# Score matmuls over all 128 rows: one zero-padded K transpose per KV head

## The chip, the cores and the metric

One Trainium2 chip, all 8 cores. Each core runs the same program on its own data: one prompt stream of 4096 positions and two sample streams of 16 positions. The time is device microseconds of the slowest core.

## The reference, cut to what matters

One encoder layer: a SwiGLU feed-forward, a mixer, and a second feed-forward, each between RMS norms. The mixer has one input projection and two branches, windowed attention with 16 query heads on 2 KV heads of width 64, and a gated MLP over 128 positions.

```
h = rms_norm(x); q, k, v, u, gv, ga, gb = split(h @ w_in)
s = q . k * 64**-0.5 + bias          # per head; bias from a T5 table; key window = 2 earlier chunks of 64 + own
p = softmax(concat(s, sink))[..., :-1];  attn = p . v
vn = layer_norm(gelu(gv));  gm = gelu(u) * (w_s . vn + b_s)
x = x + rms_norm((sigmoid(ga) * (attn @ w_ba) + sigmoid(gb) * (gm @ w_bg)) @ w_o)
```

## The kernel before, in words

The prompt of a core is cut into eight tiles of 512 positions; the sample rows are a ninth tile of 64 rows. Every tile goes through three phases, F1 (first feed-forward), M (mixer) and F2. A fixed schedule interleaves the tiles: F1 of the sample, of tile 0 and of tile 1, then M of tile 0, M of the sample, F2 of tile 0, and from tile 1 on M(n), F1(n+1), F2(n). Weights come as f32 and are converted once, by 8 concurrent DMAs from POOL, into a bf16 scratch `wsc` in device memory; every phase then streams them again in 512 KB pieces into a ring of six slots, issued from SP. All engines run in the order written; `emit` keeps for each cell of memory who wrote and read it last and puts semaphore waits ahead of an instruction.

The mixer first forms K transposed (`kT`: row = KV head x 64 + channel, column = position; 128 columns of the tile before, then 512 new), copied out of PSUM by ACT, V (`Vaug`) and Q transposed (`qT`). `qT` holds eight column groups; in group c the rows 0 to 63 are head c, which uses KV head 0, and the rows 64 to 127 are head 8+c, which uses KV head 1. Next come four `gv` units (gelu, layer-norm statistics), and then the attention steps.

Attention of a tile is 16 groups, 4 query blocks of 128 positions x 4 sets of 4 heads. Step S of a group (`att_scores`) does, for each of two key blocks, three matmuls of 512 columns into one PSUM bank: K.Q over the 64 rows of the KV head, then two matmuls with the identity as stationary operand that add the bias (a high and a low bf16 part). ACT then takes the exponential into `PT`. Step P (`att_pv`) has eight matmuls of 65 columns into PSUM bank 4, and DVE normalises out of that bank. Step T (`att_tr`), after every fourth group, transposes the result, and ACT copies it. The order on PE is S(0), S(1), P(0), S(2), P(1), ... After each step one filler is emitted while there are any: eight `u_chunk` (a projection of eight 512-column matmuls, copied out by DVE) and, after every second one, `gv_unit_b(tt)`: on ACT the layer-norm affine into the one buffer `tmpA` (below: the affine), and on POOL (on DVE in tile 0 and the sample) a multiply `tmpA<-tmpA,lngb` and an add `bufD<-tmpA,lnbb`. So the affine tt+1 on ACT waits until the add tt has released `tmpA`, and the exponentials that come behind it on ACT wait with it.

The step order as the code writes it:

```
for i in range(ng):
    steps.append(("S", i))
    if i >= 1:
        steps.append(("P", i - 1))
        if (i - 1) % 4 == 3:
            steps.append(("X", None))      # a filler alone
            steps.append(("T", (i - 1) // 4))
```

After the last T, ACT runs eight gelu, the squares of the next phase's norm and the first sigmoids, and the gate projections on PE wait for those. Line 1080 is the helper that records every instruction of PE, ACT and DVE, so most rows of the profile carry it; POOL's have lines of their own (L815 the multiply, L825 the add).

Of the kernel before, what the change touches and what calls it, by code (L numbers as in the profile page):

```python
# [9 lines left out]
F32 = mybir.dt.float32  # L10
BF16 = mybir.dt.bfloat16
# [4 lines left out]
D = 1024  # L16
# [140 lines left out]
def build_program():  # L157
# [41 lines left out]
    ACT = Eng("ACT", tr)  # L199
    DVE = Eng("DVE", tr)  # L200
# [4 lines left out]
    def ds(key):  # L205
        if key not in dsem:
            dsem[key] = DmaSem(key)
        return dsem[key]

    with ExitStack() as es:  # L210
        def sb(name, shape, dt):
            return es.enter_context(nc.sbuf_tensor(name, list(shape), dt))

        ps = es.enter_context(nc.psum_tensor("ps", [128, 4096], F32))
# [8 lines left out]
        esink = sb("esink", [128, 16], F32)  # L223
        wsT = sb("wsT", [128, 4, 128], BF16)
        wsTs = sb("wsTs", [64, 4, 16], BF16)
        kTc = sb("kTc", [128, 2, 128], BF16)
        Vc = sb("Vc", [128, 2, 2, 65], BF16)
        biasHL = sb("biasHL", [128, 2, 2, 16, 128], BF16)
        biasSHL = sb("biasSHL", [64, 2, 16, 16], BF16)
# [2 lines left out]
        hTs = [sb("hT0", [128, 8, TT], BF16), sb("hT1", [128, 8, TT], BF16)]  # L232
        hbuf = sb("hbuf", [128, 4, D], BF16)
        ring = sb("ring", [128, NSLOT, 2048], BF16)
        kT = sb("kT", [128, 640], BF16)
        kTs = sb("kTs", [128, 64], BF16)
        Vaug = sb("Vaug", [128, 5, 2, 65], BF16)
        Vnew = sb("Vnew", [64, 2, 65], BF16)
        kvst = sb("kvst", [128, 256], F32)
# [22 lines left out]
        sgt = sb("sgt", [128, 2, 512], F32)  # L262
        tmpA = sb("tmpA", [128, D], F32)
        tmpB = sb("tmpB", [128, D], F32)
        junk = tmpB[:].bitcast(BF16)[:, 0:D]
        tmpB2 = sb("tmpB2", [128, D], F32)
        gvst = sb("gvst", [64, D], F32)
        ssq = sb("ssq", [128, 4], F32)
        rstd = sb("rstd", [128, 4], F32)
# [9 lines left out]
        qT = sgaT = bufA  # L279
# [4 lines left out]
        def bank(b):  # L284
            return ps[:, b * 512:(b + 1) * 512]
# [4 lines left out]
        def pcell(b, q0=0, q1=4):  # L290
            return [("ps", b)]
# [82 lines left out]
        for i in range(NPIECE):  # L374
            for (d_ap, s_ap) in conv_aps(i):
                k = nconv % NCONV
                nconv += 1
                ev = POOL.emit(lambda e, d_ap=d_ap, s_ap=s_ap: e.dma_start(out=d_ap, in_=s_ap),  # L378
                               writes=[("convsem", k)], dma=ds("conv%d" % k))
# [26 lines left out]
        def late_init():  # L406
            PE.emit(lambda e: e.matmul(out=ps[0:16, 0:384], lhsT=tbl_sb[:], rhs=oh_sb[:], start=True, stop=True),
                    reads=["tbl_sb", "oh_sb"] + XR, writes=pcell(0))
# [3 lines left out]
            for kind in range(2):  # L412
# [4 lines left out]
                        reads=["tsc"], writes=cells, dma=ds("bias%d" % kind))  # L417
                for cc in range(4):
                    PE.emit(lambda e: e.matmul(out=bank(cc), lhsT=jsb[:, 0:128],
                                               rhs=brt[:, cc * 512:(cc + 1) * 512], start=True, stop=True),  # L420
                            reads=cells + ["jsb"] + XR, writes=pcell(cc))
# [4 lines left out]
                             reads=pcell(cc) + [("bias", kind)], writes=[("bias", kind)])  # L426
            PE.emit(lambda e: e.matmul(out=bank(4)[0:64, 0:256].rearrange("p (h q) -> p h q", h=16), lhsT=jsb[:, 128:192],
                                       rhs=brt[:, 0:2048].rearrange("p (h q) -> p h q", h=16)[:, :, 0:16], start=True, stop=True),
                    reads=[("bufE", c_) for c_ in range(8)] + ["jsb"] + XR, writes=pcell(4))
            DVE.emit(lambda e: e.tensor_copy(out=biasSHL[:, 0, :, :].rearrange("p h q -> p (h q)"), in_=bank(4)[0:64, 0:256]),  # L430
                     reads=pcell(4), writes=[("biasS", 0), ("biasS", 32)])
            DVE.emit(lambda e: e.tensor_tensor(out=biasSHL[:, 1, :, :].rearrange("p h q -> p (h q)"), in0=bank(4)[0:64, 0:256],
                                               in1=biasSHL[:, 0, :, :].rearrange("p h q -> p (h q)"), op=ALU.subtract),
                     reads=pcell(4) + [("biasS", 0)], writes=[("biasS", 0), ("biasS", 32)])
# [5 lines left out]
            for g in range(4):  # L440
                PE.emit(lambda e, g=g: e.transpose(out=ps[:, 512 + g * 128:512 + (g + 1) * 128], in_=ws_sb[:, g, :],
                                                   identity=identf[:]),
                        reads=["ws_sb", "identf"] + XR, writes=[("ps", 1)])
            DVE.emit(lambda e: e.tensor_copy(out=wsT[:].rearrange("p g i -> p (g i)"), in_=bank(1)),
                     reads=pcell(1), writes=["wsT"])
            DVE.emit(lambda e: e.tensor_copy(out=wsTs[0:16, :, :], in_=wsTs_f[0:16, :, :]), reads=["wsTs_f0"], writes=["wsTs0"])
            DVE.emit(lambda e: e.tensor_copy(out=wsTs[32:48, :, :], in_=wsTs_f[32:48, :, :]), reads=["wsTs_f32"], writes=["wsTs32"])
            for s in range(2):
                PE.emit(lambda e, s=s: e.transpose(out=ps[:, 1024 + s * 128:1024 + (s + 1) * 128], in_=ck_sb[:, s, :],
                                                   identity=identf[:]),  # L450
                        reads=["ck_sb", "identf"] + XR, writes=[("ps", 2)])
            DVE.emit(lambda e: e.tensor_copy(out=kTc[:].rearrange("p s k -> p (s k)"), in_=ps[:, 1024:1280]),
                     reads=[("ps", 2)], writes=["kTc"])
            DVE.emit(lambda e: e.memset(Vc[:, :, :, 64:65], 1.0), writes=["Vc1"])
            DVE.emit(lambda e: e.tensor_copy(out=Vc[:, :, :, 0:64],
                                             in_=cv_sb[:].rearrange("p s (k d) -> p s k d", k=2)),
                     reads=["cv_sb"] + XR, writes=["Vc"])
# [161 lines left out]
        def mixer(tl, hi, hooks):  # L619
# [7 lines left out]
            skv = next_piece("kv")  # L627
            fm_group(skv, 0, hT, 0, NC, hc)
            if samp:
                ACT.emit(lambda e: e.copy(out=kTs[:, 0:64], in_=bank(0)[:, 0:64]), reads=pcell(0), writes=["kTs"])  # L630
            else:
                ACT.emit(lambda e: e.copy(out=kT[:, 128:640], in_=bank(0)), reads=pcell(0),
                         writes=[("kT", b_) for b_ in range(1, 5)])
            for tt in range(tl.ntt):
                b = 1 + tt % 3
                tm_group(skv, hT, tt, P, b, 0, hc, pcell(b))
                src = bank(b)[:P, 0:256]
                if samp:
                    ACT.emit(lambda e: e.copy(out=Vnew[:, :, 0:64], in_=src[:, 128:256].rearrange("p (k d) -> p k d", k=2)),
                             reads=pcell(b), writes=["Vnew"])  # L640
                    ACT.emit(lambda e: e.copy(out=kvst[0:64, :], in_=src), reads=pcell(b), writes=["kvst"])
                    for s_ in range(2):
                        POOL.emit(lambda e: e.dma_start(out=nks[16 * s_:16 * s_ + 16, :], in_=kvst[32 * s_:32 * s_ + 16, 0:128]),
                                  reads=["kvst"], dma=ds("o_nks%d" % s_))
                        POOL.emit(lambda e: e.dma_start(out=nvs[16 * s_:16 * s_ + 16, :], in_=kvst[32 * s_:32 * s_ + 16, 128:256]),
                                  reads=["kvst"], dma=ds("o_nvs%d" % s_))
                else:
                    ACT.emit(lambda e: e.copy(out=Vaug[:, 1 + tt, :, 0:64], in_=src[:, 128:256].rearrange("p (k d) -> p k d", k=2)),
                             reads=pcell(b), writes=[("V", 1 + tt)])
# [4 lines left out]
            for j in range(4):  # L654
                sq_ = next_piece("q")
                for lc in range(2):
                    c = 2 * j + lc
                    b = c % 4
                    fm_group(sq_, lc, hT, b, NC, hc)
                    ACT.emit(lambda e: e.mul(out=qT[:, c, 0:NC], in_=bank(b)[:, 0:NC], mul=0.125),  # L660
                             reads=pcell(b), writes=[("abc", c)])
# [9 lines left out]
            def att_scores(gi_):  # L671
                ui, grp = gi_ // 4, gi_ % 4
                s_, jq = units[ui]
                k = grp // 2
                c0 = (grp % 2) * 4
                h0 = k * 8 + c0
                gpar = gi_ % 2
                if samp:
                    c_lo = 32 * s_
                    rhs_q = qT[k * 64:(k + 1) * 64, c0:c0 + 4, c_lo:c_lo + 16]  # L680
                    blocks = [dict(lhsT=kTc[k * 64:(k + 1) * 64, s_, :], M=128, p0=0, pn=128,
                                   idl=identb[:, :], bh=biasHL[:, 0, 0, h0:h0 + 4, 0:16], bl=biasHL[:, 1, 0, h0:h0 + 4, 0:16],
                                   v=Vc[:, s_, k, :], rd=["kTc", ("bias", 0)], vr=["Vc", "Vc1"]),
                              dict(lhsT=kTs[k * 64:(k + 1) * 64, 0:64], M=64, p0=c_lo, pn=16,
                                   idl=identb[c_lo:c_lo + 16, 0:64], bh=biasSHL[c_lo:c_lo + 16, 0, h0:h0 + 4, :],
                                   bl=biasSHL[c_lo:c_lo + 16, 1, h0:h0 + 4, :], v=Vnew[c_lo:c_lo + 16, k, :],
                                   rd=["kTs", ("biasS", c_lo)], vr=["Vnew", "Vnew1"])]
                else:
                    rhs_q = qT[k * 64:(k + 1) * 64, c0:c0 + 4, jq * 128:(jq + 1) * 128]
                    blocks = []  # L690
                    for kind, blk in ((0, jq), (1, jq + 1)):
                        if kind == 0 and tl.first and jq == 0:
                            continue
                        blocks.append(dict(lhsT=kT[k * 64:(k + 1) * 64, blk * 128:(blk + 1) * 128], M=128,
                                           p0=0, pn=128, idl=identb[:, :], bh=biasHL[:, 0, kind, h0:h0 + 4, :],
                                           bl=biasHL[:, 1, kind, h0:h0 + 4, :], v=Vaug[:, blk, k, :],
                                           rd=[("kT", blk), ("bias", kind)], vr=[("V", blk), "Vaug1"]))
                ginfo[gi_] = (blocks, gpar, h0, ui)
                for bi, bk in enumerate(blocks):
                    b = gpar * 2 + bi  # L700
                    p0, pn = bk["p0"], bk["pn"]
                    def sfn(e):
                        o = bank(b)[0:bk["M"], 0:NQ].rearrange("p (g q) -> p g q", g=4)
                        e.matmul(out=o, lhsT=bk["lhsT"], rhs=rhs_q, start=True, stop=False)
                        e.matmul(out=o, lhsT=bk["idl"], rhs=bk["bh"], start=False, stop=False)
                        return e.matmul(out=o, lhsT=bk["idl"], rhs=bk["bl"], start=False, stop=True)
                    PE.emit(sfn, reads=[("abc", c) for c in range(c0, c0 + 4)] + bk["rd"] + ["identb"], writes=pcell(b))
                    ACT.emit(lambda e: e.activation(
                        out=PT[p0:p0 + pn, gpar, bi, :, 0:Q],
                        in_=bank(b)[p0:p0 + pn, 0:NQ].rearrange("p (g q) -> p g q", g=4),  # L710
                        func=AF.Exp), reads=pcell(b), writes=[("PT", gpar, bi)])
# [51 lines left out]
            def tbsel(tt):  # L763
                if tt == 0:
                    return tmpB, ["tmpB"]
                if tt == 1:
                    return tmpB2, ["tmpB2"]
                return hbuf32[:, (tt - 2) * 1024:(tt - 1) * 1024], [("hbuf", 2 * (tt - 2)), ("hbuf", 2 * (tt - 2) + 1)]

            def gv_unit(tt):  # L770
# [112 lines left out]
            if samp:  # L883
                DVE.emit(lambda e: e.memset(bufE[:], 0.0), writes=[("bufE", c_) for c_ in range(8)])
            if not samp and not tl.last:
                DVE.emit(lambda e: e.tensor_copy(out=kT[:, 0:128], in_=kT[:, 512:640]), reads=[("kT", 4)], writes=[("kT", 0)])
                DVE.emit(lambda e: e.tensor_copy(out=Vaug[:, 0, :, 0:64], in_=Vaug[:, 4, :, 0:64]), reads=[("V", 4)], writes=[("V", 0)])
            AT_cells = [("abc", 8 + c_) for c_ in range(8)]

# [30 lines left out]
            for j in range(4):  # L920
# [6 lines left out]
                for lc in range(2):  # L927
# [3 lines left out]
                             reads=pcell(2 + c % 2), writes=[("abc", c)])  # L931
# [3 lines left out]
                for lc in range(2):  # L935
# [3 lines left out]
                             reads=pcell(4 + c % 2), writes=[("abc", 16 + c)])  # L939
            mT = bufD.rearrange("p a b -> p (a b)").rearrange("p (c t) -> p c t", c=8)  # L940
            gm_cells = [("bufE", c) for c in range(8)]
            for j in range(4):
                sa_ = next_piece("ba")
                sb_ = next_piece("bg")
                for lc in range(2):
# [7 lines left out]
                    else:  # L953
                        t1, t2, c1, c2 = sgt[:, 0, 0:NC], sgt[:, 1, 0:NC], ("sgt", 0), ("sgt", 1)
                    DVE.emit(lambda e: e.tensor_tensor(out=t1, in0=bank(bA)[:, 0:NC], in1=sgaT[:, oc, 0:NC], op=ALU.mult),
                             reads=pcell(bA) + [("abc", oc)], writes=[c1])
                    DVE.emit(lambda e: e.tensor_tensor(out=t2, in0=bank(bB)[:, 0:NC], in1=sgbT[:, oc, 0:NC], op=ALU.mult),
                             reads=pcell(bB) + [("abc", 16 + oc)], writes=[c2])
                    EW.emit(lambda e: e.tensor_tensor(out=mT[:, oc, 0:NC], in0=t1, in1=t2, op=ALU.add),  # L959
                            reads=[c1, c2], writes=[("bufD", t_) for t_ in range(4)])  # L960
            hooks[2]()
            for j in range(4):
                s_o = next_piece("o")
                half, j2 = j // 2, j % 2
                for tt in range(tl.ntt):
                    b = tt * 2 + half
# [196 lines left out]
```

How the kernel before makes its waits and increments, by code:

```python
                def call(*a, **kw):  # L1076
                    if self._pending is not None and kw.get("accum_out") is not None:
                        self._e.wait_ge(*self._pending)
                        self._pending = None
                    res = real(*a, **kw)
                    if self._pending is not None:
                        res._wait_ge(*self._pending)
                        self._pending = None
                    return res
# [3 lines left out]
            def run(e):  # L1088
                items = eng_rec.items
                prox = FirstWait(e) if attach else None
                for idx, it in enumerate(items):
                    if it[0] == "w":
                        if attach and idx + 1 < len(items) and items[idx + 1][0] == "o":
                            prox._pending = (sems[it[1]], it[2])
                        else:
                            e.wait_ge(sems[it[1]], it[2])
                    else:
                        ins = it[1](prox if attach else e)
                        assert not attach or prox._pending is None
                        ins.then_inc(sems[it[2][0]], it[2][1])
```

## Time and profile before

| what | value |
|---|---|
| time, median of 2 runs | 3979.94 us (3733.88 and 4226.01) |
| the profiled execution | 3730.5 us, span of its slowest core 3729.0 us |
| PE busy | 3264.6 us, 88% of the span |
| DVE, ACT, POOL busy | 29%, 27%, 14% |
| mean granted TensorE clock, cores | 0.940 to 0.950 |
| chain that ended last | PE 78%, DMA 6%, ACT 4%, DVE 4% |

PE is busy nearly throughout, and the chain of work that ended last runs through it, so a step of the attention counts where PE is held up in it. Busy matmul times overlap their neighbours, since matmuls are pipelined: what a matmul costs on PE is read from one start to the next. A granted clock of 1.00 is 2.4 GHz and 0.50 is 1.2 GHz.

### The profile page before, as it was taken

The numbers are of one execution on the slowest core, as the hardware profiler recorded it, in microseconds if no ns is written. First come the engines' busy times: TensorE is split into PE (matmuls) and PEld (weight loads), VectorE is DVE, ScalarE is ACT, GpSimd is POOL, SyncE is SP. The second block draws the span as 40 slices with busy tenths as digits, with TensorE's granted clock in tenths as the row PEclk, the third lists the DMA queues.
The fourth block names the chain that finished last, engine by engine and source line by source line (L and its number), as shares of the span: only waits on it lengthen the run. The fifth ranks groups of instructions, "written<-read, shape, count | busy, mean of one in ns | idle before, by whom it ended". The sixth has DMA issues, their size and how long they took to land.

```text
span 3729.0 us, 45719 instructions; the slowest of 8 cores (3715.4 to 3729.0 us)
## 1 busy us (share of the span) xinstructions
PE 3264.6 (88%) x17326; PEld 1523.6 (41%) x17326; DVE 1099.9 (29%) x2580; ACT 1016.9 (27%) x1638; POOL 521.5 (14%) x415
## 2 busy tenths in 40 slices
PE   0239998849999998999899999999999989999886
PEld 0124443424444444444344444444444434444443
DVE  0212224422432323322332233232332233213321
ACT  0012124122432224212512243222421251115220
POOL 1111001000220012100220032002200022003200
PEclk9759999769999999999999999999999999999988
DMA  9999999994434452444344443445244534443473
GB/s 157 148 187 204 199 202 157 208 185 153 141 123 146 145 181 90 142 147 156 110 141 148 152 136 124 150 144 182 86 146 146 165 103 144 144 153 110 149 225 102
DMA packets 244075, 561.92 MB, mean 151 GB/s; under 512 B 38944, under 2 KB 115088, under 8 KB 243856
## 3 DMA queue, kind: packets, MB, share of 16 engines
q1 hardware_dynamic: 140192, 472.97, 41.2%
q0 software_dynamic: 103664, 86.03, 16.7%
q8 instruction: 138, 2.26, 0.2%
q14 instruction: 81, 0.66, 0.1%
HBM read 593.61 MB, written 69.13 MB: 178 GB/s over the span
## 4 chain that ended last, share of the span: by engine, by line
PE 78%; DMA 6%; ACT 4%; DVE 4%; issue 3%; another core or an unknown queue 3%; POOL 1%; ACTq 0%; SPq 0%; DVEq 0%; POOLq 0%
PE ps L1080 78%; DMA ring<-wsc 3%; DMA wsc<-f1u 2%; ACT tmpB L1080 2%; ACT bufABC L1080 1%; DMA wsc<-f1d 1%; DVE nwt L1080 1%; ACT L1080 1%; DVE stmp L1080 0%; DVE obuf L1080 0%; DVE tmpA L1080 0%; POOL wsc L378 0%; DVE nwy L1080 0%; POOL bufD L959 0%
## 5 line engine op out<-in xcount | busy, mean ns | idle before, releaser
L1080 PE MATMUL ps<-hT,ring 128*128 128x512 bf16 (+1 forms) x8712 | 1783.6, 367 | 144.4 <-DMA ring<-wsc 42.5
L1080 PEld LDWEIGHTS ps<-hT,ring 128*128 128x128 bf16 x8712 | 806.4, 102 | 1075.2 <-issue 84.1
L1080 PE MATMUL ps<-ring,bufABC 128*128 128x512 bf16 (+1 forms) x2904 | 642.6, 383 | 34.1 <-DMA ring<-wsc 33.5
L1080 ACT ACTIVATE sgt<-ps 128x512 f32<-128x512 f32 (+1 forms) x396 | 219.1, 554 | 1050.7 <-PE ps L1080 942.8
L1080 DVE TENSOR_TENSOR bufABC<-ps,sgt 128x512 bf16<-128x512 f32 (+1 forms) x396 | 250.0, 638 | 813.8 <-PE ps L1080 683.2
L1080 PEld LDWEIGHTS ps<-ring,bufABC 128*128 128x128 bf16 (+1 forms) x2904 | 285.5, 99 | 387.3 <-DMA ring<-wsc 38.8
L1080 ACT ACTIVATE tmpB<-ps 128x1024 bf16<-128x1024 f32 (+2 forms) x116 | 118.8, 1024 | 1043.0 <-PE ps L1080 1035.9
L1080 DVE TENSOR_TENSOR tmpA<-ps,gb 128x1024 f32<-128x1024 f32 (+1 forms) x51 | 62.3, 1221 | 737.3 <-ACT tmpB L1080 701.4
L540 POOL TENSOR_SCALAR tmpA<-tmpA,rstd 128x1024 f32<-128x1024 f32 x20 | 22.4, 1118 | 1613.4 <-DVE tmpA L1080 1613.4
L1080 ACT ACTIVATE PT<-ps 128x512 bf16<-128x512 f32 (+2 forms) x268 | 150.4, 574 | 130.9 <-PE ps L1080 130.8
L1080 ACT ACTIVATE bufABC<-ps 128x512 bf16<-128x512 f32 (+1 forms) x216 | 117.0, 555 | 190.3 <-PE ps L1080 132.4
L1080 PE MATMUL ps<-biasHL,identb 128*128 128x512 bf16 (+1 forms) x520 | 157.3, 385 | 0.0
L1080 PE MATMUL ps<-ring,hT 128*128 128x512 bf16 (+2 forms) x792 | 148.3, 347 | 8.4 <-DMA ring<-wsc 8.4
L1080 PE MATMUL ps<-bufE,ring 128*128 128x512 bf16 (+1 forms) x576 | 125.7, 363 | 16.1 <-DMA ring<-wsc 16.1
L1080 PE MATMUL ps<-bufABC,ring 128*128 128x512 bf16 (+1 forms) x576 | 125.8, 364 | 10.7 <-DMA ring<-wsc 10.7
L1080 PE MATMUL ps<-ring,bufD 128*128 128x512 bf16 (+1 forms) x528 | 117.7, 383 | 15.1 <-DMA ring<-wsc 7.5
L1080 PE MATMUL ps<-identb,hbuf 128*128 128x128 bf16 (+1 forms) x792 | 52.6, 229 | 85.4 <-ACT hbuf L1080 85.4
L1080 DVE TENSOR_TENSOR hT<-ps,gcol 128x1024 bf16<-128x1024 bf16 (+1 forms) x99 | 112.6, 1197 | 3.4 <-PE ps L1080 3.4
L1080 PEld LDWEIGHTS ps<-ring,hT 128*128 128x128 bf16 (+1 forms) x792 | 78.1, 99 | 77.1 <-issue 11.8
L917 POOL TENSOR_TENSOR bufE<-stmp,bufABC 128x512 bf16<-128x512 f32 x56 | 63.5, 1155 | 322.2 <-DVE stmp L1080 316.8
L1080 ACT ACTIVATE tmpB<-xbuf 128x1024 bf16<-128x1024 f32 x96 | 101.2, 1054 | 6.9 <-ACT tmpB L1080 0.4
L1080 ACT ACTIVATE hbuf<-xbuf,rstd 128x1024 bf16<-128x1024 f32 x96 | 102.1, 1137 | 0.0
(134 smaller groups left out, 1966.4 us busy)
## 6 DMA issues: line engine op xcount, KB each, us to landing
ring<-wsc SPq DMA_DIRECT2D x891, 512.0 KB, 3.9
xbuf<-xp POOLq DMA_DIRECT2D x8, 2048.0 KB, 13.7
yp<-xbuf POOLq DMA_DIRECT2D x32, 512.0 KB, 6.5
wsc<-win POOLq DMA_DIRECT2D x17, 512.0 KB, 70.6
wsc<-f1g POOLq DMA_DIRECT2D x11, 512.0 KB, 56.5
wsc<-f1u POOLq DMA_DIRECT2D x11, 512.0 KB, 63.2
wsc<-f1d POOLq DMA_DIRECT2D x11, 512.0 KB, 60.2
wsc<-f2g POOLq DMA_DIRECT2D x11, 512.0 KB, 62.6
```

Source lines behind the costliest of these rows:

```text
L540: POOL.emit(lambda e: e.tensor_scalar(out=tb[:P, :], in0=tb[:P, :], scalar1=rstd[:P, tt:tt + 1], scalar2=0.0, op0=ALU.mult, op1=ALU.add), ...
L917: EW.emit(lambda e: e.tensor_tensor(out=gmT[:, c, :], in0=stmp[:, b, :], in1=uT[:, c, :], op=ALU.mult), reads=[("stmp", b), ("abc", 16 + c ...
L1080: res = real(*a, **kw)
```

## The change

`kT`, `kTs` (new sample rows) and `kTc` (cached sample rows) get one more index, the KV head, and all 128 rows for each head. They are zeroed once at the start, and the K of head k is copied into rows 64k to 64k+63 of its own copy; the other 64 rows stay zero. The score matmul then takes all 128 rows of that copy and of `qT`. The copies out of PSUM become two of 64 rows where there was one of 128, and the copy that carries the last 128 columns to the next tile moves two heads. To make room, `tmpB2` is dropped, and `gv` unit 1 keeps its values in `sgt`, a buffer of the feed-forward and of the branch merge.

```diff
-        kT = sb("kT", [128, 640], BF16)
+        kT = sb("kT", [128, 2, 640], BF16)
...
-        tmpB2 = sb("tmpB2", [128, D], F32)
...
-            DVE.emit(lambda e: e.tensor_copy(out=kTc[:].rearrange("p s k -> p (s k)"), in_=ps[:, 1024:1280]),
-                     reads=[("ps", 2)], writes=["kTc"])
+            DVE.emit(lambda e: e.memset(kTc[:], 0.0), writes=["kTc"])
+            DVE.emit(lambda e: e.memset(kT[:], 0.0), writes=[("kT", b_) for b_ in range(5)])
+            DVE.emit(lambda e: e.memset(kTs[:], 0.0), writes=["kTs"])
+            for k_ in range(2):
+                DVE.emit(lambda e: e.tensor_copy(out=kTc[k_ * 64:(k_ + 1) * 64, :, k_, :],
+                                                 in_=ps[k_ * 64:(k_ + 1) * 64, 1024:1280].rearrange("p (s k) -> p s k", s=2)),
+                         reads=[("ps", 2)], writes=["kTc"])
...
-                ACT.emit(lambda e: e.copy(out=kT[:, 128:640], in_=bank(0)), reads=pcell(0),
-                         writes=[("kT", b_) for b_ in range(1, 5)])
+                for k_ in range(2):
+                    ACT.emit(lambda e: e.copy(out=kT[k_ * 64:(k_ + 1) * 64, k_, 128:640], in_=bank(0)[k_ * 64:(k_ + 1) * 64, :]),
+                             reads=pcell(0), writes=[("kT", b_) for b_ in range(1, 5)])
...
-                    rhs_q = qT[k * 64:(k + 1) * 64, c0:c0 + 4, jq * 128:(jq + 1) * 128]
+                    rhs_q = qT[:, c0:c0 + 4, jq * 128:(jq + 1) * 128]
...
-                        blocks.append(dict(lhsT=kT[k * 64:(k + 1) * 64, blk * 128:(blk + 1) * 128], M=128,
+                        blocks.append(dict(lhsT=kT[:, k, blk * 128:(blk + 1) * 128], M=128,
...
-                    return tmpB2, ["tmpB2"]
+                    return sgt[:].rearrange("p a b -> p (a b)"), [("sgt", 0), ("sgt", 1)]
...
-                DVE.emit(lambda e: e.tensor_copy(out=kT[:, 0:128], in_=kT[:, 512:640]), reads=[("kT", 4)], writes=[("kT", 0)])
+                DVE.emit(lambda e: e.tensor_copy(out=kT[:, :, 0:128], in_=kT[:, :, 512:640]), reads=[("kT", 4)], writes=[("kT", 0)])
```

The order of matmuls on PE stays as it was. On ACT, at the head of the mixer of a prompt tile, this stood before:

```order
L1080 ACTIVATE tmpB,ssq<-ps 128x1024 x4
L1080 CAST kT<-ps 128x512
L1080 CAST Vaug<-ps 128x2x64 x4
L1080 ACTIVATE bufABC<-ps 128x512 x8
L1080 ACTIVATE tmpB<-ps 128x1024 x2
```

and this stands there now:

```order
L1087 ACTIVATE tmpB,ssq<-ps 128x1024 x4
L1087 CAST kT<-ps 64x512 x2
L1087 CAST Vaug<-ps 128x2x64 x4
L1087 ACTIVATE bufABC<-ps 128x512 x8
L1087 ACTIVATE tmpB<-ps 128x1024
L1087 ACTIVATE sgt<-ps 128x1024
```

One cast of K has become two, ahead of the casts of V, and the second of the gv gelus writes `sgt`.

## Rows read from the trace of the kernel before

**Rows 1.** The page: span, engine busy time and share, chain by engine, DMA tenths.

```profile
span 3729.0 us, 45719 instructions; the slowest of 8 cores (3715.4 to 3729.0 us)
PE 3264.6 (88%) x17326; PEld 1523.6 (41%) x17326; DVE 1099.9 (29%) x2580; ACT 1016.9 (27%) x1638; POOL 521.5 (14%) x415
DMA  9999999994434452444344443445244534443473
PE 78%; DMA 6%; ACT 4%; DVE 4%; issue 3%; another core or an unknown queue 3%; POOL 1%; ACTq 0%; SPq 0%; DVEq 0%; POOLq 0%
```

**Rows 2.** Groups by shape, PE: rows*columns loaded, tile, count, busy us, mean ns, idle.

```profile
L1080 PE MATMUL ps<-bufABC,kT 64*128 64x512 bf16 x252 | 98.9, 393 | 0.0
```

**Rows 3.** Timeline, PE, tile 3: start us, us, operation, count, [idle <-releaser].

```profile
1791.65 0.41 PE L1080 MATMUL ps<-Vaug,PT 128*128 128x65 bf16 x8
1791.89 1.89 PE L1080 MATMUL ps<-hT,ring 128*128 128x512 bf16 x8
...
1816.75 0.39 PE L1080 MATMUL ps<-bufABC,kT 64*128 64x512 bf16 x1
1817.06 0.60 PE L1080 MATMUL ps<-biasHL,identb 128*128 128x512 bf16 x2
1817.60 0.39 PE L1080 MATMUL ps<-bufABC,kT 64*128 64x512 bf16 x1
...
1818.36 0.40 PE L1080 MATMUL ps<-Vaug,PT 128*128 128x65 bf16 x8
1818.70 0.39 PE L1080 MATMUL ps<-bufABC,kT 64*128 64x512 bf16 x1
...
1831.03 0.42 PE L1080 MATMUL ps<-Vaug,PT 128*128 128x65 bf16 x8 [0.93 <-DVE obuf L1080]
```

**Rows 4.** Timeline, weight loads, the same stretch of tile 3.

```profile
1817.60 0.09 PEld L1080 LDWEIGHTS ps<-bufABC,kT 64*128 64x128 bf16 x1 [0.42 <-issue]
```

**Rows 5.** Timeline, PE and ACT, tile 3: the wait before P(6), the affines, exponentials.

```profile
1810.95 0.41 PE L1080 MATMUL ps<-Vaug,PT 128*128 128x65 bf16 x8 [0.28 <-ACT PT L1080]
...
1796.08 1.23 ACT L1080 ACTIVATE tmpA<-tmpB,lnp 128x1024 f32<-128x1024 f32 x1
...
1808.60 1.24 ACT L1080 ACTIVATE tmpA<-hbuf,lnp 128x1024 f32<-128x1024 f32 x1 [1.14 <-POOL bufD L825]
1809.75 2.04 ACT L1080 ACTIVATE PT<-ps 128x512 bf16<-128x512 f32 x4
```

**Rows 6.** Timeline, POOL, tile 3.

```profile
1791.78 2.35 POOL L825 TENSOR_TENSOR bufD<-tmpA,lnbb 128x1024 bf16<-128x1024 f32 x1 [0.21 <-POOL tmpA L815]
1797.46 2.35 POOL L815 TENSOR_TENSOR tmpA<-tmpA,lngb 128x1024 f32<-128x1024 f32 x1 [3.33 <-ACT tmpA L1080]
...
1809.98 2.35 POOL L815 TENSOR_TENSOR tmpA<-tmpA,lngb 128x1024 f32<-128x1024 f32 x1 [1.42 <-ACT tmpA L1080]
```

**Rows 7.** Windows: stretch, length, PE busy (count), granted clock, DMA share, GB/s.

```profile
591.70:605.10 13.40, 12.42 (x59) 0.50 1.09 117
1237.70:1245.00 7.30, 7.24 (x34) 1.00 0.30 79
```

**Rows 8.** Timeline, PE: idle ahead of those two stretches.

```profile
591.75 0.62 PE L1080 MATMUL ps<-Vaug,PT 128*128 128x65 bf16 x8 [3.12 <-DVE obuf L1080]
...
1237.76 2.55 PE L1080 MATMUL ps<-hT,ring 128*128 128x512 bf16 x11 [2.12 <-DVE bufABC L1080]
```

**Rows 9.** Windows, all engines (PE, PEld, DVE, ACT, POOL), after the sample's mixer.

```profile
760.00:820.00 60.00, 21.28 (x251) 15.83 (x249) 12.26 (x44) 5.83 (x14) 4.18 (x8) 0.56 1.01 194
```

**Rows 10.** Timelines: ACT's K cast, PE's V projections; DVE's memset, PE's wait at start-up.

```profile
1750.36 0.58 ACT L1080 CAST kT<-ps 128x512 bf16<-128x512 f32 x1
...
1749.97 3.66 PE L1080 MATMUL ps<-ring,hT 128*128 128x256 bf16 x32
...
175.97 3.47 DVE L1080 MEMSET bufE<- 128x4096 bf16 x1 [0.84 <-PE ps L1080]
...
187.25 0.58 PE L1080 MATMUL ps<-hT,ring 128*128 128x64 bf16 x8 [4.50 <-DMA ring<-wsc]
```

More of the change, by code:

```diff
@@ L225, in build_program @@
         wsTs = sb("wsTs", [64, 4, 16], BF16)
-        kTc = sb("kTc", [128, 2, 128], BF16)
+        kTc = sb("kTc", [128, 2, 2, 128], BF16)
         Vc = sb("Vc", [128, 2, 2, 65], BF16)
@@ L234, in build_program @@
         ring = sb("ring", [128, NSLOT, 2048], BF16)
-        kT = sb("kT", [128, 640], BF16)
-        kTs = sb("kTs", [128, 64], BF16)
+        kT = sb("kT", [128, 2, 640], BF16)
+        kTs = sb("kTs", [128, 2, 64], BF16)
         Vaug = sb("Vaug", [128, 5, 2, 65], BF16)
@@ L629, in mixer @@
             if samp:
-                ACT.emit(lambda e: e.copy(out=kTs[:, 0:64], in_=bank(0)[:, 0:64]), reads=pcell(0), writes=["kTs"])
-            else:
-                ACT.emit(lambda e: e.copy(out=kT[:, 128:640], in_=bank(0)), reads=pcell(0),
-                         writes=[("kT", b_) for b_ in range(1, 5)])
+                for k_ in range(2):
+                    ACT.emit(lambda e: e.copy(out=kTs[k_ * 64:(k_ + 1) * 64, k_, :], in_=bank(0)[k_ * 64:(k_ + 1) * 64, 0:64]),
+                             reads=pcell(0), writes=["kTs"])
+            else:
+                for k_ in range(2):
+                    ACT.emit(lambda e: e.copy(out=kT[k_ * 64:(k_ + 1) * 64, k_, 128:640], in_=bank(0)[k_ * 64:(k_ + 1) * 64, :]),
+                             reads=pcell(0), writes=[("kT", b_) for b_ in range(1, 5)])
             for tt in range(tl.ntt):
@@ L679, in att_scores @@
                     c_lo = 32 * s_
-                    rhs_q = qT[k * 64:(k + 1) * 64, c0:c0 + 4, c_lo:c_lo + 16]
-                    blocks = [dict(lhsT=kTc[k * 64:(k + 1) * 64, s_, :], M=128, p0=0, pn=128,
+                    rhs_q = qT[:, c0:c0 + 4, c_lo:c_lo + 16]
+                    blocks = [dict(lhsT=kTc[:, s_, k, :], M=128, p0=0, pn=128,
                                    idl=identb[:, :], bh=biasHL[:, 0, 0, h0:h0 + 4, 0:16], bl=biasHL[:, 1, 0, h0:h0 + 4, 0:16],
                                    v=Vc[:, s_, k, :], rd=["kTc", ("bias", 0)], vr=["Vc", "Vc1"]),
-                              dict(lhsT=kTs[k * 64:(k + 1) * 64, 0:64], M=64, p0=c_lo, pn=16,
+                              dict(lhsT=kTs[:, k, :], M=64, p0=c_lo, pn=16,
                                    idl=identb[c_lo:c_lo + 16, 0:64], bh=biasSHL[c_lo:c_lo + 16, 0, h0:h0 + 4, :],
```

## The prediction

> **What bounds the kernel now.** I read the page first: PE is busy 88% of a span of 3729.0 us, and the chain that ended last runs 78% through it [rows 1]. The DMA row tells the span's two parts apart: the first nine of 40 slices, some 840 us, have the DMA engines full, while weights are converted; after that they are half idle. So time taken off PE counts in full only after that point. The groups by shape then give the size of what is edited: 252 score matmuls over 64 rows [rows 2], 28 in tile 0 (its first query block has no earlier keys) and 32 in each of tiles 1 to 7. Their 393 ns each is a matmul's way through the array and overlaps the next; the price is read from the starts in the timeline.
>
> **What a 64-row score matmul costs.** In a dense run of 128-row matmuls of 512 columns, eight take 1.89 us; with some 0.38 us for the last one's way, the starts lie (1.89 - 0.38)/7 = 0.216 us apart, though each has a weight load of its own [rows 3]. In the score blocks the bias matmul starts 0.31 us after the K.Q matmul (1816.75 to 1817.06), 0.10 too late, and the next K.Q matmul comes 0.54 us after a pair of bias matmuls has begun (1817.06 to 1817.60), 0.11 more than 2 x 0.216. From P to the next K.Q it is 0.34, where P to a 128-row projection is 0.24 (1791.65 to 1791.89), again 0.10 too much [rows 3]. So PE loses about 0.1 us going into a 64-row matmul and 0.1 us coming out. The load engine says how: the K load begins at 1817.60, with its own matmul, after 0.42 us idle [rows 4]; it has not run ahead under the matmul before. A whole group of two blocks and P takes 1818.70 - 1816.75 = 1.95 us; without the losses it is 6 x 0.216 + 0.24 = 1.54 us, **0.207 us less per block**.
>
> **The change, part by part.** *Score matmuls.* All neighbours now have 128 rows, so I take the full 0.207 us; the bounds are 0 (the loss comes from something else) and 0.207. Zero rows cost no column, so the matmul stays at 512 columns.
>
> *Tiles 1 to 7.* 32 blocks would give 32 x 0.207 = 6.6 us per tile, but the first half of the attention has a second clock, the layer norm on POOL. The multiplies of blocks 1 and 3 start at 1797.46 and 1809.98 [rows 6], 6.26 us per block, and the affine on ACT waits for POOL's add, so the exponentials of S(6), queued behind affine 3 on ACT (1808.60, 1.14 us idle for POOL), already delay P(6) by 0.28 us [rows 5]. What moves this train earlier is affine 1 (1796.08 [rows 5]), which ACT reaches after the exponentials of S(3): eight blocks earlier, 8 x 0.207 = 1.66 us, hence at 1794.42; POOL's add 0, due out at 1791.78 + 2.35 = 1794.13 [rows 6], just permits that. So P(6) moves from 1810.95 to 1809.29. PE itself, 16 blocks into the attention, would be there 16 x 0.207 = 3.31 us earlier than 1810.67, at 1807.36, and stands idle 1.93 us instead of 0.28. From P(6) on there are 16 blocks (S(8) to S(15)) with nothing else due: PE needs 1.54 us per group, ACT two exponentials of 2.04/4 = 0.51 us [rows 5], and P to P through DVE takes the 0.41 us of a P and 0.93 us of waiting, 1.34 us, where nothing lies between [rows 3]; PE stays the longest. They give 3.31 us. A tile gains 1.66 + 3.31 = 4.97 us, and what follows on ACT (the last copy, gelu, sigmoid) moves with it. Seven tiles: **34.8 us**.
>
> *Tile 0 and the sample.* Up to 28 x 0.207 = 5.8 us on PE; but behind them PE waits for weights: in 760 to 820 us it is busy 21.28 of 60 us with the DMA engines full [rows 9]. Earlier compute asks sooner for pieces from the same full DMA, with the same bytes still to convert. I take 0 and keep 5.8 for the range.
>
> *Edits costed at nothing.* The second K cast on ACT, about 0.58 us per tile, ends near 1751.6 (1750.36 + 2 x 0.58, and a wait between); PE wants the bank of the first V projection again for the fourth of four, at 1749.97 + 3/4 x 3.5 = 1752.6, and bank 0 for Q near 1753.5 [rows 10]. If that slack failed, seven tiles would pay at most 7 x 0.6 = 4 us. The memsets: 1920 columns at the 3.47 us per 4096 of a memset of its kind, 1.6 us, and one more cast of about 0.4 us on DVE at 175 us, ahead of a wait of PE for the ring of 4.50 us [rows 10] that takes them up. The copy that carries K moves 256 columns instead of 128 where DVE has nothing to do. `sgt`: the feed-forward's last use is a whole down-projection before gv unit 1 writes it, and the branch merge comes after the affine has read it: no new wait.
>
> The sum against the profiled execution, 3730.5 us (the timed runs were 3733.88 and 4226.01, median 3979.94; the second was a disturbed run, and I predict for undisturbed ones): 3730.5 - 34.8 = 3696 us.
>
> **A rule against it.** All K, bias and identity loads now go into the same rows that the matmul in flight uses. In the dense run just that happens, and the starts stay 0.216 us apart [rows 3]. The Trainium skill, "TensorE: Matmul & The Clock Gate", Part 3 on packing small matmuls, says that a weight load overlaps a running matmul only when their row groups differ; its Part 2 allows it also into a background weight buffer. By the first sentence alone the loads would lie open after the change too and the sum would be near 3730 us; the trace agrees with the second.
>
> **The rivals.** (a) *Nothing is released*: the 0.2 us hangs on K itself (a load in the same rows that cannot run ahead, say of `kT` with `qT`), not on the change of 64 to 128 rows. For it: the trace has no 128-row K load. Against it: every other 128-row load is hidden. The time stays at 3730 us. 8%. (b) *POOL does not hold it*: if the train shifted by more (affine 1 earlier, POOL quicker), all 252 blocks count, 252 x 0.207 = 52.2 us, 3678 us. Against it: add 0 is in the way at 1794.13. 12%. (c) *Half of it goes into a new wait*, at P(6) or between P and the bank that DVE empties, or in the cast: 7 x 2.5 = 17 us, 3713 us. 12%. (d) *Slower*: the new idle of 1.93 us before P(6) drops the granted clock. In tile 0 a wait of 3.12 us at the same place [rows 8] is followed by 13.40 us at 0.50, the 1.2 GHz level [rows 7]: up to 6.7 us lost. In seven tiles that would be 7 x (6.7 - 4.97) = 12 us more than before, 3743 us. It decides when the clock stays low for longer than 9.9 us. Against it: a wait of 2.12 us before a feed-forward [rows 8] leaves the clock at 1.00 [rows 7]. 5%.
>
> **How the numbers follow.** The forecast has 62%, with 3683 to 3707 us of its own (tile 0 and the cast at their bounds, and 0.2% for the run). With (b) and (c) that makes 86%: 3676 to 3724 us leaves out (a), (d) and the 1% of anything else. Two per cent, about what a measurement of this kernel tells from no change, is 75 us, below 3656 or above 3805 us. No case reaches either; 2% and 3% are left for what I have not seen. So: within 2%, 95%.
>
> **What would show it.** Right: K.Q rows of 128*128 with starts 0.216 us ahead of the bias pair, no load idle of 0.42 us before them; groups of 1.54 us in the second half; P(6) waiting some 1.9 us for `PT`; affines 2 and 3 still 6.26 us apart; the attention of each tile from 1 on five us shorter; the dense feed-forward of tile 0 after 820 us starting where it did. Wrong: groups still at 1.95 us (a), P(6) with little wait (b), another releaser with more than a microsecond in each group (c), or 0.50 granted after P(6) (d).

## The result, and the profile after

The median of eleven timed runs is 3752.95 us (3693.99 to 4083.14), beside 3837.01 us for ten of the kernel before. Six of the eleven were disturbed, with the cores of one die at a lower clock, and all that follows is of undisturbed runs. The other five took 3694 to 3698 us, where the kernel before took 3733 to 3736 us; the ratio is 0.9896, with a 95% interval of 0.9881 to 0.9912. That is a gain of 1.0%, clear of the interval and below the 2% that counts as a difference here. The profiled execution took 3696.18 us.

The page of the changed kernel, lines as in [rows 1]:

```profile
span 3694.6 us, 45420 instructions; the slowest of 8 cores (3682.4 to 3694.6 us)
DMA  9999999994434452444344443445344434443463
PE 77%; DMA 7%; ACT 4%; DVE 4%; issue 4%; another core or an unknown queue 3%; POOL 1%; ACTq 0%; SPq 0%; DVEq 0%; POOLq 0%
```

The span is 34.4 us shorter and has the same shape. Now the score block, as in [rows 2 to 4]. First come the two groups of weight loads, before and after (columns as in [rows 2], for the load engine), then the timeline of PE and of the loads in tile 3 after:

```profile
L1080 PEld LDWEIGHTS ps<-bufABC,kT 64*128 64x128 bf16 x252 | 23.4, 93 | 76.5 <-issue 71.0
```

```profile
L1087 PEld LDWEIGHTS ps<-bufABC,kT 128*128 128x128 bf16 x252 | 24.8, 98 | 19.8 <-issue 0.8
```

```profile
1799.87 0.38 PE L1087 MATMUL ps<-bufABC,kT 128*128 128x512 bf16 x1
1800.09 0.59 PE L1087 MATMUL ps<-biasHL,identb 128*128 128x512 bf16 x2
1800.52 0.38 PE L1087 MATMUL ps<-bufABC,kT 128*128 128x512 bf16 x1
...
1801.16 0.41 PE L1087 MATMUL ps<-Vaug,PT 128*128 128x65 bf16 x8
1801.41 0.38 PE L1087 MATMUL ps<-bufABC,kT 128*128 128x512 bf16 x1
```

```profile
1800.30 0.10 PEld L1087 LDWEIGHTS ps<-bufABC,kT 128*128 128x128 bf16 x1
```

A group takes 1801.41 - 1799.87 = 1.54 us where it took 1.95, and the K load begins at 1800.30, 0.22 us ahead of its matmul at 1800.52, under the bias matmul in flight; the 71.0 us of idle "issue" ahead of the K loads are gone. The attention as a whole, from the start of the first K.Q to the start of ACT's last copy, in tile 3 before and after:

```profile
1781.18 0.39 PE L1080 MATMUL ps<-bufABC,kT 64*128 64x512 bf16 x1
...
1833.03 1.01 ACT L1080 COPY bufABC<-ps 128x1024 bf16<-128x1024 bf16 x1 [2.48 <-PE ps L1080]
```

```profile
1765.27 0.38 PE L1087 MATMUL ps<-bufABC,kT 128*128 128x512 bf16 x1
...
1812.22 1.01 ACT L1087 COPY bufABC<-ps 128x1024 bf16<-128x1024 bf16 x1 [2.49 <-PE ps L1087]
```

It took 51.9 us before and 47.0 after, 4.9 us less. Not every tile gained as much. This is tile 2 after, where P(6) waits for the same releaser as in [rows 5], with its windows (columns as in [rows 7]), and last the window of tile 3's attention:

```profile
1391.54 0.41 PE L1087 MATMUL ps<-Vaug,PT 128*128 128x65 bf16 x8 [1.96 <-ACT PT L1087]
...
1395.43 1.03 PE L1087 MATMUL ps<-identb,obuf 128*128 128x128 bf16 x8 [0.93 <-DVE obuf L1087]
```

```profile
1389.18 1.24 ACT L1087 ACTIVATE tmpA<-hbuf,lnp 128x1024 f32<-128x1024 f32 x1 [1.98 <-POOL bufD L832]
```

```profile
1362.70:1392.20 29.50, 27.38 (x179) 1.00 0.55 196
1392.30:1399.10 6.80, 5.65 (x31) 0.50 0.00 0
1399.10:1412.60 13.50, 10.61 (x109) 1.00 0.01 1
1762.70:1809.50 46.80, 42.46 (x311) 1.00 0.38 135
```

After 1.96 us idle the granted clock stands at 0.50, 1.2 GHz, for 6.8 us, and this tile's attention takes 49.9 us. Of the 56 attentions of tiles 1 to 7 on the eight cores, 30 take about 47 us, 13 about 48.3 (3.4 us at 0.50 after P(6)) and 13 about 50 (6.8 us); the mean is 48.0. P(6) waits 1.93 to 2.27 us in all 56, in those whose clock stays at 1.00 as well (1.95 us in tile 3). Before, all 56 took 51.8 to 52.3 us.

Stage by stage, as the mean of all eight cores of the two profiled executions. The marks are the K cast of a tile on ACT, its first K.Q, its last attention copy and the next tile's K cast:

| stretch, us | before | after | change |
|---|---|---|---|
| start to tile 0's K cast | 525.9 | 526.3 | +0.4 |
| projections of tile 0, to its attention | 32.5 | 31.9 | -0.6 |
| attention of tile 0 | 57.9 | 50.0 | -7.9 |
| from there to tile 1's K cast (sample's mixer, feed-forwards) | 321.6 | 323.0 | +1.4 |
| attention of tiles 1 to 7, together | 363.5 | 336.0 | -27.5 |
| the rest of tiles 1 to 7 | 2422.1 | 2421.7 | -0.4 |
| span | 3723.7 | 3688.9 | -34.8 |

The sum equals the forecast's 34.8 us; its parts do not.

### The profile page after: what moved, and what is told of

It reads as the page before. It is cut to its first block, busy times and chain, and to the rows that moved or that the text cites. A ratio compares the mean times of both kernels' runs of the same rounds, so it can differ in the third digit from the quotient of the medians.

```text
span 3694.6 us, 45420 instructions; the slowest of 8 cores (3682.4 to 3694.6 us)
## 1 busy us (share of the span) xinstructions
PE 3197.4 (87%) x17014; PEld 1534.6 (42%) x17326; DVE 1103.0 (30%) x2584; ACT 1018.0 (28%) x1647; POOL 522.3 (14%) x415
## 4 chain that ended last, share of the span: by engine, by line
PE 77%; DMA 7%; ACT 4%; DVE 4%; issue 4%; another core or an unknown queue 3%; POOL 1%; ACTq 0%; SPq 0%; DVEq 0%; POOLq 0%
PE ps L1087 77%; DMA ring<-wsc 3%; ACT tmpB L1087 2%; DMA wsc<-f1d 1%; DMA wsc<-f1g 1%; ACT bufABC L1087 1%; DMA wsc<-f1u 1%; DVE nwt L1087 1%; ACT L1087 1%; DVE stmp L1087 1%; DVE obuf L1087 0%; POOL wsc L377 0%; DVE tmpA L1087 0%; DVE nwy L1087 0%
## 5 line engine op out<-in xcount | busy, mean ns | idle before, releaser
L1087 ACT ACTIVATE sgt<-ps 128x512 f32<-128x512 f32 (+2 forms) x404 | 227.2, 563 | 1080.4 <-PE ps L1087 968.8
L1087 ACT ACTIVATE tmpB<-ps 128x1024 bf16<-128x1024 f32 (+3 forms) x108 | 110.6, 1024 | 1056.4 <-PE ps L1087 1049.5
L1087 PE MATMUL ps<-biasHL,identb 128*128 128x512 bf16 (+1 forms) x495 | 149.4, 380 | 1.8 <-issue 0.7
```

What stands on the lines that cost most here:

```text
L1087: res = real(*a, **kw)
```

## The experiments

Ratios are against runs of the kernel before on the same chip, with 95% intervals. Attention and stage times are worked out as in the table, on all eight cores of the run's profiled execution. Attention times are of tiles 1 to 7, 56 cases, where no other tile is named.

**Theory 1: the loss is that of a change of height on PE.** First its undoing alone:

```diff
-                    rhs_q = qT[:, c0:c0 + 4, jq * 128:(jq + 1) * 128]
+                    rhs_q = qT[k * 64:(k + 1) * 64, c0:c0 + 4, jq * 128:(jq + 1) * 128]
...
-                        blocks.append(dict(lhsT=kT[:, k, blk * 128:(blk + 1) * 128], M=128,
+                        blocks.append(dict(lhsT=kT[k * 64:(k + 1) * 64, k, blk * 128:(blk + 1) * 128], M=128,
```

(and the same for the sample's `kTc` and `kTs`)

> The changed kernel with everything it added (zeroed copies of K per head, two casts, gv unit 1 in sgt), but the K.Q matmul takes the 64 rows of its head again. Theory 1 (the height of the score matmul is all of it): each K.Q matmul loses 0.1 us on either side again, groups of 1.95 us, the attention of a tile from 1 on 51.9 us, no fall of the clock after P(6), tile 0's attention 54 to 68 us as before, the whole 3729 to 3738 us. Rival (the other edits, buffers or casts, bring a part): attention between 47 and 51 us, the whole between 3700 and 3725 us.

Measured: 3733.3 to 3738.1 us, ratio 0.9989 (0.9968 to 1.0011). The attention takes 51.8 to 52.2 us on every core, tile 0's 54.1 to 68.1. The loads idle as before:

```profile
L1087 PEld LDWEIGHTS ps<-bufABC,kT 64*128 64x128 bf16 x252 | 23.4, 93 | 77.4 <-issue 71.8
```

So the second cast, the memsets, the wider copy and `sgt` neither cost nor bring anything that shows within 0.3%, and the gain comes with the height of the score matmul. The next run, on the kernel before, asks whether each 64-row matmul pays or each change of height:

```diff
+                def kqfn(e):
+                    ins = None
+                    for bi, bk in enumerate(blocks):
+                        o = bank(gpar * 2 + bi)[0:bk["M"], 0:NQ].rearrange("p (g q) -> p g q", g=4)
+                        ins = e.matmul(out=o, lhsT=bk["lhsT"], rhs=rhs_q, start=True, stop=False)
+                    return ins
...
+                PE.emit(kqfn, reads=[("abc", c) for c in range(c0, c0 + 4)] + krd, writes=kwr)
                 for bi, bk in enumerate(blocks):
...
-                        e.matmul(out=o, lhsT=bk["lhsT"], rhs=rhs_q, start=True, stop=False)
                         e.matmul(out=o, lhsT=bk["idl"], rhs=bk["bh"], start=False, stop=False)
```

> The kernel before, 64-row scores, but in each step S the K.Q matmuls of both blocks come first, then the four bias matmuls: one change from 128 to 64 rows and one back per group instead of two each. Theory 1a (the loss is paid at a change of height): a group goes from 1.95 to 1.75 us, the attention of a tile from 1 on to about 49.4 us, the whole to about 3714 us. Theory 1b (a load into the rows that a 64-row matmul uses cannot run ahead either): one loss of 0.1 us also between the two K.Q, group 1.85 us, attention 50.7 us, about 3723 us. Rival (each 64-row matmul pays 0.2 us whatever stands beside it): 1.95 us, 51.9 us, 3730 us.

Measured: 3712.9 to 3715.4 us, ratio 0.9918 (0.9887 to 0.9949), attention 49.4 or 49.5 us in 43 of 56 cases and 49.6 to 50.1 in the others. PE and its loads in tile 3 (of the four bias matmuls of this group the trace has three):

```profile
1810.50 0.60 PE L1090 MATMUL ps<-bufABC,kT 64*128 64x512 bf16 x2
1811.03 1.04 PE L1090 MATMUL ps<-biasHL,identb 128*128 128x512 bf16 x3
1811.91 0.41 PE L1090 MATMUL ps<-Vaug,PT 128*128 128x65 bf16 x8
1812.25 0.60 PE L1090 MATMUL ps<-bufABC,kT 64*128 64x512 bf16 x2
```

```profile
1812.24 0.11 PEld L1090 LDWEIGHTS ps<-bufABC,kT 64*128 64x128 bf16 x2
```

The group takes 1812.25 - 1810.50 = 1.75 us. From the first K.Q to the bias it is 0.53 us, two matmuls and one loss of 0.1. The second K.Q costs 0.216 us like any other: its load goes into the very 64 rows that are in use, and still it has run ahead (the two loads stand together, 0.11 us). Theory 1a holds to 0.01 us. The rival that a 64-row matmul itself costs 0.2 us falls, and so does 1b. "TensorEngine Tiling (Array Packing)" of the Trainium skill, Key Properties, says that changing the tiling mode, not only the tile, drains TensorE; the trace agrees, and puts 0.10 us on each change.

**Theory 2: the wait before P(6) holds back part of the gain, and lowers the clock.** First the wait is taken away, by giving POOL no shared buffer to hold:

```diff
-                ACT.emit(lambda e: e.activation(out=tmpA[:P, :], in_=tb[:P, :], func=AF.Identity,
+                ACT.emit(lambda e: e.activation(out=tb[:P, :], in_=tb[:P, :], func=AF.Identity,
...
-                EW.emit(lambda e: e.tensor_tensor(out=tmpA[:P, :], in0=tmpA[:P, :], in1=lngb[:P, :], op=ALU.mult),
+                EW.emit(lambda e: e.tensor_tensor(out=tb[:P, :], in0=tb[:P, :], in1=lngb[:P, :], op=ALU.mult),
...
-                    EW.emit(lambda e: e.tensor_tensor(out=vn[:P, tt, :], in0=tmpA[:P, :], in1=lnbb[:P, :], op=ALU.add),
+                    EW.emit(lambda e: e.tensor_tensor(out=vn[:P, tt, :], in0=tb[:P, :], in1=lnbb[:P, :], op=ALU.add),
```

> The changed kernel, with the affine of gv_unit_b and the multiply behind it written in place into the gv unit's own buffer, so that ACT no longer waits for POOL to free tmpA. Theory 2 (the wait before P(6) holds back a quarter of the gain and drops the clock): no idle before P(6), no granted 0.50 some 28 us after S(0), the attention of each tile from 1 on 45.3 us instead of 47.0 to 50.0, the whole about 3676 us. Rival (another wait, of P for DVE or of the exponentials behind the affine, takes its place): attention 46.5 us or more with a new releaser; the whole 3688 us or more.

Measured: 3673.2 to 3674.1 us (three runs), ratio 0.9818 (0.9759 to 0.9878; whether that reaches 2% stays unclear), attention 44.9 us in all 56 cases. P(5), P(6) and the attention's window in tile 3:

```profile
1783.27 0.40 PE L1087 MATMUL ps<-Vaug,PT 128*128 128x65 bf16 x8
...
1784.83 0.41 PE L1087 MATMUL ps<-Vaug,PT 128*128 128x65 bf16 x8
```

```profile
1758.70:1803.60 44.90, 41.19 (x323) 1.00 0.38 121
```

P(6) follows P(5) in 1.56 us with no wait, and the clock stays at 1.00. The attention is 51.9 - 44.9 = 7.0 us shorter than before: the full 32 x 0.207 = 6.6 us, and about the 0.28 us of the wait before P(6) in the kernel before [rows 5]. This version is quicker than both kernels. The same edit with 64-row scores:

```diff
-                ACT.emit(lambda e: e.activation(out=tmpA[:P, :], in_=tb[:P, :], func=AF.Identity,
+                ACT.emit(lambda e: e.activation(out=tb[:P, :], in_=tb[:P, :], func=AF.Identity,
...
```

> The kernel before with the same in-place affine alone. Theory 2: with 64-row scores PE reaches P(6) only 0.28 us ahead of the exponentials, so only that goes: attention 51.5 us, the whole 3727 us, no change that can be measured. Rival (the in-place affine is worth 10 us or more by itself, with any scores): 3720 us or less.

Measured: 3731.6 to 3738.0 us, ratio 0.9990 (0.9967 to 1.0014), attention 51.4 us in 50 of 56 cases, 51.6 to 51.8 in the others. So with 64-row scores the wait is worth little: seven attentions take 360.2 us instead of 363.5. On the changed kernel the same edit takes them from 336.0 to 314.0 us; of these 22.0 us some 19 exist only since the scores became quicker. In the last run on this theory the wait is kept, and only PE's idle is filled:

```diff
             for kind, i in steps:
+                if kind == "P" and i == 6 and not samp and not tl.first:
+                    fm_group(ustate["slot"], 1, hT, 6, NC, hc)
                 if kind == "S":
```

> The changed kernel with the last u projection of the tile done once more just ahead of P(6) in tiles 1 to 7: eight idle-filling matmuls, 1.73 us, into a bank that nobody reads any more; the wait of the exponentials for POOL stays. Theory 2 (the wait itself costs 1.66 us a tile, and beyond that only by the clock that falls after the idle): idle before P(6) 0.2 us, no granted 0.50 some 28 us after S(0), attention of every tile from 1 on 47.0 us, the whole about 3689 us, some 7 us below the changed kernel though it does more work. Rival (the clock falls there for another reason, or the added work delays P(6)): attention 48 to 51 us in half of the tiles or more, the whole 3696 us or more.

Measured: 3688.9 to 3691.5 us (three runs), ratio 0.9867 (0.9825 to 0.9909), attention 46.9 to 47.6 us in all 56 cases. The filler, P(6) and the window behind it, in tile 3:

```profile
1788.89 1.89 PE L1089 MATMUL ps<-hT,ring 128*128 128x512 bf16 x8
1791.02 0.41 PE L1089 MATMUL ps<-Vaug,PT 128*128 128x65 bf16 x8 [0.23 <-ACT PT L1089]
```

```profile
1791.00:1805.00 14.00, 12.13 (x118) 1.00 0.12 39
```

P(6) starts when it did, 28.2 us after the first K.Q, and with eight useless matmuls ahead of it, 1.7 us of work per tile, the seven attentions take 329.5 us instead of 336.0: in none of the 56 does the clock fall within 10 us of P(6). Those 6.5 us were the clock alone, lowered by the idle; the wait itself, with the clock at 1.00, costs the other 15.5 us to 314.0. The whole is some 6 us quicker, as the stages say; as a ratio it is not told apart from the changed kernel's, which was run on another chip.

**Theory 3: compute saved while the DMA engines are full does not count.** Tile 0 is made later:

```diff
             fm_group(skv, 0, hT, 0, NC, hc)
+            if tl.first:
+                for _ in range(4):
+                    fm_group(skv, 0, hT, 0, NC, hc)
```

> The changed kernel with the K projection of tile 0 done four more times, 32 more matmuls, 6.9 us of PE at the head of tile 0's mixer, while the DMA engines are still full of conversions (the result is the same). Theory 3 (the prediction's own: the full DMA sets when tile 0 and the sample are done, so a few us of PE time there do not count): K cast of tile 1 at the same time as without, the whole within 2 us of the changed kernel, 3694 to 3698 us. Rival, now the likelier (the sample's mixer streams its 33 pieces at about 4 us each from whenever it starts, so a shift passes through whole): stretch from tile 0's attention to tile 1's mixer unchanged at 322 to 324 us, the whole 6 to 8 us longer, 3701 to 3705 us.

Measured: 3700.8 to 3703.8 us, where the changed kernel had 3694.0 to 3698.0; ratio to before 0.9900 (0.9865 to 0.9935). The K projection, eight matmuls and the 32 added ones, ahead of ACT's K cast:

```profile
527.79 8.79 PE L1090 MATMUL ps<-hT,ring 128*128 128x512 bf16 x40
```

Tile 0's K cast comes 6.2 us later (532.5 for 526.3, mean of the cores), the stretch from its attention to tile 1 is 321.8 us for 323.0, and the end comes 5.5 us later. Theory 3 falls: nearly all of a delay in front of the sample's mixer arrives at the end. That the reverse holds too is in the table above: tile 0's attention ended some 8 us earlier after the change, and tile 1's K cast came some 7 us earlier. The times of e5 and of the changed kernel are of two chips; the stages agree with them.

## Why the prediction was right or wrong

- *What a 64-row score matmul costs, 0.207 us*: right. The group went to 1.54 us, and e1 and e2 show the cause, a change of height, at 0.10 us each way.
- *The rule against it*: the K load of 128 rows begins 0.22 us before its matmul, under a matmul in the same rows. The sentence of "TensorE: Matmul & The Clock Gate" (the Trainium skill, Part 3) that a load overlaps only where row groups differ does not hold here. The trace agrees with that of Part 2, by which a load into a background weight buffer runs ahead as well; which buffer was used, no run here shows. Rival (a) is out.
- *Tiles 1 to 7, 4.97 us each*: the mechanism was right, and so was the size wherever the clock held (46.9 to 47.3 us; P(6) waits 1.96 us where 1.93 was worked out, for `PT` behind an affine that waits for POOL). But the term was mis-sized: 34.8 us were forecast and 27.5 measured, because what rival (d) named did happen, in 26 of 56 cases, for 3.4 or 6.8 us and not for the 13.4 us of tile 0 [rows 7]. I had set it aside on one row, a wait of 2.12 us that left the clock at 1.00 [rows 8]. The wait before P(6) itself leaves it at 1.00 in 30 of 56 cases, so one such row excludes nothing. What tells the 26 cases from the 30 is not shown. It is not the 0.93 us of idle before the transposes, two steps on: it stands in all 56, and in the 26 it began 2.3 us or more after P(6), when the clock had fallen already, 0.2 to 1.4 us after P(6).
- *Tile 0 and the sample, 0 us*: the step that failed. I read a full DMA [rows 9] as a fixed end, and put the term at nothing. It is no such end: tile 0 gave 7.9 us in its attention, 1.4 of them were lost again behind it, and the rest arrived at tile 1; a delay passes through in the same way (e5). Nor was 5.8 us the bound. On the cores whose clock fell for 3.4 us only (two before, six after) tile 0 took about 54 us before and 50 after, 4 us. The rest is the clock, which in the kernel before lay at 0.50 for 6.8 us or longer on six of eight cores in tile 0, after the change on one. This part varies from run to run: e1 and e4, with scores as in the kernel before, took 61.2 and 65.0 us on the mean in tile 0 where that kernel took 57.9, with the clock low for some 40 us on the worst cores. In e2, with half the changes of height, tile 0 took 52.9 us, and in the four runs with 128-row scores 50; in these five the clock lay low for 6.8 us at most. Why it stays low longer with more changes of height is not shown.
- *Edits costed at nothing*: right (e1). The memsets and the added cast took about 2.2 us more on DVE, and tile 0's K cast came 0.4 us later.
- *The sum and the range*: 3696 us is the profiled execution to 0.2 us, but by luck: two errors of opposite sign, 6.5 us too little for tile 0 (7.9 - 1.4) and 7.3 too much for tiles 1 to 7. The range of 3676 to 3724 us holds the 3694 to 3698 us of the result and not the median of all eleven, 3752.95 us: it was built around one profiled execution of 3730.5 us, while the median on record was 3979.94 us, and so it said nothing of a median. "Within 2%" was right.

## What to carry to other kernels

A matmul over 64 rows between matmuls over 128 can cost its neighbours time: read the gap from start to start, count the changes of height, and either pad with zeros or put the short ones side by side. Before a gain on the bounding engine is summed up, follow the engines that pace it. Here a shared buffer, held by POOL and waited for by ACT, took 15.5 of the 49.5 us that seven attentions had to give (363.5 to 314.0), and the idle that it left on PE took another 6.5 through the clock. One row in which the clock held does not show that it will hold. A stretch with the DMA engines full is not a fixed end: try whether a shift passes through it.

## What the runs showed of the hardware

The same wait of PE before P(6), 1.93 to 2.27 us, stands in all 56 attentions; in 26 of them the granted clock then fell to 0.50 for 3.4 or 6.8 us, and in 30 it stayed at 1.00. With 1.7 us of needless matmuls in the wait's place (e6), or with no wait (e3), it did not fall there in any of 56, and the needless work made the seven attentions 6.5 us shorter. Two 64-row matmuls into the same rows follow each other at 0.216 us, as 128-row matmuls do, so it is the change of height that PE pays for, 0.10 us, and not the height. Filling up K to 128 rows with zeros cost nothing that shows on PE: the bias matmul starts 0.22 us after the padded one.
